# A third copy for two of a down unit's five weight blocks, and its load in three transfers

### What does this kernel compute?

```python
D_MODEL = 1024
D_FF = 4 * D_MODEL
u = jax.nn.relu(rms_norm(h, lp['norm_ffn']) @ lp['w_up'])      # (1024 -> 4096)
return h + ((u * u) @ lp['w_down']).astype(h.dtype)             # (4096 -> 1024)
```

### What was edited?

Blocks a22 and s3 (index 3 and 4 of the raw tile) move to a tile of their own, which is kept three times, with the low parts over it as before; the other three blocks stay in two copies. For the room, the high parts of a22 and s3 move to another part of the memory. A unit's load, before in two transfers (a11 and a21; a12 and a22), is now in three: a22 once p4 of unit v - 3 is done, a11 and a21 once p5 of unit v - 2 is done, a12 once p2 of unit v - 2 is done. The first two loads of the next chunk are queued at the end of a chunk's loads, which is the same place in the queue. Semaphore counts follow (48 for a load instead of 32).

```diff
@@ -2326,17 +2326,19 @@
         assert p.at <= m.b0 + 4 * 32 * T
         at = m.b0 + 4 * 40 * T
         p, q = Plan(nc, at), Plan(nc, at)
-        self.raw = [p(f"down_raw{x}", [P, 5, BANK]) for x in range(2)]
+        self.raw = [p(f"down_raw{x}", [P, 3, BANK]) for x in range(2)]
+        self.last = [p(f"down_last{x}", [P, 2, BANK]) for x in range(3)]
         self.sums = p("down_sums", [P, 2, BANK])
-        self.lo = [q(f"down_lo{x}", [P, 5, BANK], F32R) for x in range(2)]
+        self.lo = [q(f"down_lo{x}", [P, 3, BANK], F32R) for x in range(2)]
+        self.last_lo = [q(f"down_last_lo{x}", [P, 2, BANK], F32R) for x in range(3)]
         self.sums_lo = q("down_sums_lo", [P, 2, BANK], F32R)
-        self.h2 = p("down_hi2", [P, 2, BANK], F32R)
         assert p.at <= m.end
         self.w = Plan(nc, m.ot_at)("u_parts", [P, 8, HF])
         assert m.ot_at + 4 * 8 * HF <= m.ring
         p = Plan(nc, m.small + 8 * T)
         self.rl = [p(f"relu{s}", [P, 2, HF]) for s in range(2)]
         self.ms = p("mean_square", [P, 2, HF])
+        self.h2 = p("down_hi2", [P, 2, BANK], F32R)
         assert p.at <= m.small_end
         (self.relu, self.sq, self.parts, self.u_hi, self.u_lo, self.pool_done, self.dve_sums, self.w_hi, self.w_lo, self.prod, self.read,
          self.mean_done, self.y_done, self.y_out) = (sem("ff_" + x) for x in (
@@ -2358,7 +2360,7 @@
         x = v % 2
         return {"a11": (self.h1[:, 0], self.lo[x][:, 0]), "s1": (self.h1[:, 1], self.lo[x][:, 1]), "a12": (self.h1[:, 2], self.lo[x][:, 2]),
                 "s4": (self.h1[:, 3], self.sums_lo[:, 0]), "s2": (self.h1[:, 4], self.sums_lo[:, 1]),
-                "a22": (self.h2[:, 0], self.lo[x][:, 3]), "s3": (self.h2[:, 1], self.lo[x][:, 4])}[name]
+                "a22": (self.h2[:, 0], self.last_lo[v % 3][:, 0]), "s3": (self.h2[:, 1], self.last_lo[v % 3][:, 1])}[name]
 
     def produced(self, engine, v, name):
         if v >= 0:
@@ -2393,9 +2395,12 @@
 
     def load(self, sp, v):
         x = v % 2
-        for half in range(2):
-            self.produced(sp, v - 2, ("p5", "p4")[half])
-            sp.dma_start(self.raw[x][:, 2 * half:2 * half + 2, :], self.m.d_down[v][:, 2 * half:2 * half + 2, :]).then_inc(self.loaded[x], 16)
+        self.produced(sp, v - 3, "p4")
+        sp.dma_start(self.last[v % 3][:, 0, :], self.m.d_down[v][:, 3, :]).then_inc(self.loaded[x], 16)
+        self.produced(sp, v - 2, "p5")
+        sp.dma_start(self.raw[x][:, 0:2, :], self.m.d_down[v][:, 0:2, :]).then_inc(self.loaded[x], 16)
+        self.produced(sp, v - 2, "p2")
+        sp.dma_start(self.raw[x][:, 2, :], self.m.d_down[v][:, 2, :]).then_inc(self.loaded[x], 16)
 
     def sync(self, sp):
         sp.wait_ge(self.ring.product, self.base - 8)
@@ -2404,13 +2409,10 @@
             self.fetch(sp, t)
         self.load(sp, 1)
         for c in range(CHUNKS):
-            if c:
-                self.load(sp, UNITS * c)
-                self.load(sp, UNITS * c + 1)
             for t in range(2 * UNITS * c + 4, min(2 * UNITS * (c + 1) + 4, 2 * UNITS * CHUNKS)):
                 self.fetch(sp, t)
-            self.load(sp, UNITS * c + 2)
-            self.load(sp, UNITS * c + 3)
+            for v in range(UNITS * c + 2, min(UNITS * c + 6, UNITS * CHUNKS)):
+                self.load(sp, v)
         for v in range(UNITS):
             for r in range(2):
                 k = UNITS * r + v
@@ -2456,7 +2458,7 @@
             nc.scalar.activation(w1[:, 0:2, :], self.raw[v % 2][:, 0:2, :], ACT.Copy).then_inc(self.w_hi, 1)
 
         def split_a12(v):
-            act.wait_ge(self.loaded[v % 2], 32 * (v // 2) + 32)
+            act.wait_ge(self.loaded[v % 2], 48 * (v // 2) + 48)
             self.produced(act, v - 1, "p2")
             nc.scalar.activation(w1[:, 2, :], self.raw[v % 2][:, 2, :], ACT.Copy).then_inc(self.w_hi, 1)
 
@@ -2469,7 +2471,7 @@
         def split_last(v):
             act.wait_ge(self.pool_done, self.pool_count(v) + 2)
             self.produced(act, v - 1, "p4")
-            nc.scalar.activation(w2[:], self.raw[v % 2][:, 3:5, :], ACT.Copy).then_inc(self.w_hi, 1)
+            nc.scalar.activation(w2[:], self.last[v % 3][:], ACT.Copy).then_inc(self.w_hi, 1)
 
         for c in range(CHUNKS):
             for q in range(UNITS * c, UNITS * c + UNITS):
@@ -2528,10 +2530,10 @@
 
         def sum_s2(v):
             dve.wait_ge(self.pool_done, self.pool_count(v) + 1)
-            dve.wait_ge(self.loaded[v % 2], 32 * (v // 2) + 32)
+            dve.wait_ge(self.loaded[v % 2], 48 * (v // 2) + 48)
             self.produced(dve, v - 1, "p6")
-            raw = self.raw[v % 2]
-            nc.vector.tensor_tensor(self.sums[:, 1, :], raw[:, 3, :], raw[:, 4, :], ALU.add).then_inc(self.dve_sums, 1)
+            last = self.last[v % 3]
+            nc.vector.tensor_tensor(self.sums[:, 1, :], last[:, 0, :], last[:, 1, :], ALU.add).then_inc(self.dve_sums, 1)
 
         def sum_s4(v):
             self.produced(dve, v - 1, "p3")
@@ -2553,7 +2555,7 @@
 
         def split_last(v):
             dve.wait_ge(self.w_hi, 4 * v + 4)
-            nc.vector.tensor_tensor(self.lo[v % 2][:, 3:5, :], self.raw[v % 2][:, 3:5, :], self.h2[:].bitcast(F32), ALU.subtract).then_inc(self.w_lo, 1)
+            nc.vector.tensor_tensor(self.last_lo[v % 3][:], self.last[v % 3][:], self.h2[:].bitcast(F32), ALU.subtract).then_inc(self.w_lo, 1)
 
         def take(v, name, r, half):
 
@@ -2653,12 +2655,12 @@
 
         def sums(v):
             x = v % 2
-            raw = self.raw[x]
-            pool.wait_ge(self.loaded[x], 32 * (v // 2) + 32)
-            self.produced(pool, v - 2, "p7")
-            nc.gpsimd.tensor_tensor(raw[:, 4, :], raw[:, 1, :], raw[:, 0, :], ALU.subtract).then_inc(self.pool_done, 1)
+            raw, last = self.raw[x], self.last[v % 3]
+            pool.wait_ge(self.loaded[x], 48 * (v // 2) + 48)
+            self.produced(pool, v - 3, "p7")
+            nc.gpsimd.tensor_tensor(last[:, 1, :], raw[:, 1, :], raw[:, 0, :], ALU.subtract).then_inc(self.pool_done, 1)
             pool.wait_ge(self.pool_done, self.pool_count(v) + 1)
-            nc.gpsimd.tensor_tensor(raw[:, 1, :], raw[:, 1, :], raw[:, 3, :], ALU.add).then_inc(self.pool_done, 1)
+            nc.gpsimd.tensor_tensor(raw[:, 1, :], raw[:, 1, :], last[:, 0, :], ALU.add).then_inc(self.pool_done, 1)
 
         sums(0)
         pool.wait_ge(self.mean_done, 1)
```

### Where does the old version spend its time?

The page is one execution under the profiler, slowest core; times in us unless marked ns, Lnnn a source line. Parts: engine busy times, 40 slices in busy tenths (PEclk is TensorE's granted clock), DMA queues, the critical chain, the costliest instruction groups (busy, mean ns, idle before and its releaser), DMA issues.

```text
span 1417.5 us, 31057 instructions
## 1 busy us (share of the span) xinstructions
PE 1351.4 (95%) x10947; PEld 1286.1 (91%) x10947; DVE 842.1 (59%) x1663; ACT 665.9 (47%) x1585; POOL 332.4 (23%) x509
## 2 busy tenths in 40 slices
PE   7999999999999999999999999999987997987987
PEld 7888889999999999999898988999987997987987
DVE  6766565474664665755656665556784474465565
ACT  5643332565565665655445554222452452442531
POOL 0600000564554554555000000004601101101000
PEclk9999999999999999999999999999998998998998
DMA  6033222665645645655546543332421232231212
GB/s 237 27 116 98 88 69 68 192 173 162 186 143 173 179 143 173 178 161 157 170 141 214 189 155 98 117 120 90 148 90 60 92 99 74 80 105 60 76 45 76
DMA packets 110356, 177.92 MB, mean 126 GB/s; under 512 B 13185, under 2 KB 84162, under 8 KB 108482
## 3 DMA queue, kind: packets, MB, share of 16 engines
q1 hardware_dynamic: 110210, 176.05, 39.9%
HBM read 163.98 MB, written 11.89 MB: 124 GB/s over the span
## 4 chain that ended last, share of the span: by engine, by line
PE 83%; DVE 3%; DMA 2%; issue 2%; POOL 2%; ACT 1%; ACTq 0%; DVEq 0%; POOLq 0%
PE ps L1382 26%; PE ps L2693 12%; PE ps L2732 10%; PE ps L1844 9%; PE ps L1669 8%; PE ps L659 6%; DMA down_raw<-in_down 2%; PE ps L1408 2%; PE ps L725 1%; PE ps L745 1%; POOL down_raw L2659 1%; POOL down_raw L2661 1%; DVE down_lo L2543 1%; PE ps L1895 1%; PE ps L1398 1%
## 5 line engine op out<-in xcount | busy, mean ns | idle before, releaser
L1382 PE MATMUL ps<-wq_hi,ct_hi 128*128 128x260 f32 x1024 | 301.4, 294 | 1.4 <-POOL ct_lo L1064 1.4
L1382 PE MATMUL ps<-wq_hi,ct_lo 128*128 128x260 f32 x1024 | 289.5, 283 | 0.0
L1382 PE MATMUL ps<-wq_lo,ct_hi 128*128 128x260 f32 x1024 | 289.3, 283 | 0.0
L1229 DVE TENSOR_REDUCE k_sums<-k_squares 128x8 f32<-128x512 f32 (+1 forms) x256 | 175.3, 685 | 173.5 <-ACT k_squares L1127 171.1
L1064 POOL TENSOR_TENSOR ct_lo<-ct_raw,ct_hi 128x256 fp32r<-128x256 f32 x256 | 188.8, 738 | 356.4 <-ACT ct_hi L1120 196.9
L1127 ACT ACTIVATE k_squares<-ps 128x512 f32<-128x512 f32 x256 | 153.2, 598 | 169.6 <-PE ps L1382 165.5
L1382 PEld LDWEIGHTS ps<-wq_hi,ct_hi 128*128 128x128 f32 x1024 | 193.2, 189 | 4.9 <-issue 3.8
L1382 PEld LDWEIGHTS ps<-wq_lo,ct_hi 128*128 128x128 f32 x1024 | 193.1, 189 | 0.0
L1382 PEld LDWEIGHTS ps<-wq_hi,ct_lo 128*128 128x128 f32 x1024 | 192.6, 188 | 0.0
L2732 PE MATMUL ps<-u_hi,down_hi 128*128 128x260 f32 x448 | 136.6, 305 | 46.0 <-DVE down_lo L2543 38.5
L2732 PEld LDWEIGHTS ps<-u_hi,down_hi 128*128 128x128 f32 x448 | 93.0, 208 | 49.0 <-DVE down_lo L2543 40.1
(11 more groups left out here) (349 smaller groups left out, 3267.2 us busy)
## 6 DMA issues: line engine op xcount, KB each, us to landing
ct_raw<-in_ct SPq DMA_DIRECT2D x256, 144.0 KB, 2.3
c_values<-in_c SPq DMA_DIRECT2D x256, 128.0 KB, 2.4
ring_raw<-in_wmain SPq DMA_DIRECT2D x40, 512.0 KB, 4.1
ring_raw<-in_up SPq DMA_DIRECT2D x32, 512.0 KB, 3.6
down_raw<-in_down SPq DMA_DIRECT2D x32, 512.0 KB, 4.5
z_scratch<-z_staged SPq DMA_DIRECT2D x16, 268.0 KB, 4.5
z<-z_scratch SPq DMA_DIRECT2D x4, 1072.0 KB, 7.0
state_new<-in_state SPq DMA_DIRECT2D x4, 1024.0 KB, 5.0
```

Source lines behind the costliest of these rows:

```text
L1229: dve.tensor_reduce(to, k2[:, j].rearrange("p b h d -> p (b h) d"), AX.X, ALU.add).then_inc(red_done, 1)
L1382: mm = nc.tensor.matmul(k_ps[j % 2][:, f, 0:WQN], ch[:, j, r * P:(r + 1) * P], of_sequence(w, b)[:, r, f, :], start=(r == 0 and x == 0), s ...
```

### How fast was the old version?

| | |
|---|---|
| Median of three runs | 1422.05 us |
| Profiled execution | 1419.34 us, span 1417.5 us |
| TensorE matmuls busy | 1351.4 us (95%) |
| VectorE, ScalarE, GpSimd busy | 842.1, 665.9, 332.4 us |
| Down stage matmuls | 1344, first at 1048.1 us, last at 1413.7 us |
| Mean granted TensorE clock | 0.977 |
| Loads of down weights | 32 transfers of 512 KB, 4.5 us from issue to landing (median) |

### What happened to the run time?

Faster: a run takes 4.0% less time than it did.

The changed kernel took a median of 1365.23 us (four runs, 1361.67 to 1371.33); the kernel before took 1422.7 us beside it. The ratio is 0.9603, with a 95% interval of 0.9563 to 0.9643, so the change saves 57.5 us. The profiled execution took 1361.67 us, with a span of 1359.8 us and a mean granted clock of 0.999.

A forecast was written before the change was run, and what follows sets the result against it. TensorE was taken to set the time where the change acts. Removing waits and half clock gives 38.5 + 4 x 5.2 = 59 us, less 3 us for late unit 2 loads: 1366 us, range 1358 to 1379 us.

The forecast's parts named there:

- The main cause: Down stage, units 2 and 3 of each chunk: eight waits of the first product for split weights, 38.5 us in all.
- the third copy as what frees the load: Down-stage loads: a third copy lets the load start with the iteration's second product, not after its last; all eight waits go.
- the finer transfers only as a risk: Down-stage loads: three transfers in smaller rows, beside the up weights, might take about twice as long.
- The clock as a term of its own: TensorE behind the down-stage waits: matmuls at half the clock lose about 5.2 us a chunk, counted as 4 x 5.2.
- every matmul after the change pass in 0.121 us: TensorE in the down stage: at the full clock a chunk's 336 matmuls, 0.121 us each, could pass in 40.5 us.
- The deduction of 3 us: Unit 2's load in three chunks: queued behind up weights, it may land about 1 us late; 3 us off the gain.
- The margin: Down-stage loads after the change: nine products, 13.0 us, cover the 9.3 us from load to split weights.
- The way to no gain: Down stage: slower transfers and GpSimd and VectorE slowing each other bring every wait back, 1424 us; within 0.3% had 0.03.

### Why was the prediction right?

**The main cause.** Before the change, the first product of units 2 and 3 of each chunk waited eight times for its split weights, 38.5 us in all, because the second half of a unit's load could not start before the last product of the unit two before had read its place. The change lets the last two blocks, a12 and a22, start six and seven products earlier, and the load then ends before TensorE needs it: TensorE's idling in the four down stages fell from 46.0 to 7.9 us, and the same matmuls took 19.0 us less because the granted clock rose from 0.88 to 1.00. These two terms, 57.1 us, are nearly all of the measured 57.5 us (1422.7 to 1365.23 us). The prediction had both, as 38.5 and 20.8 us.

**That it takes both parts was assumed, and the runs show it.** The prediction named the third copy as what frees the load, and the finer transfers only as a risk. Against 1422.52 us for the kernel before, the three finer transfers with two copies took 1415.56 us, and three copies with a12 held back until the last product took 1414.98 us; only the third copy and an early a12 together give 1365 us. GpSimd waits for the whole load, so the block that is released last sets the chain, whichever it is. Each of the two brings 7 to 8 us, by a smaller last transfer: 32.8 and 33.0 us of waiting instead of 38.5. A third copy with two transfers, the second as early as a12's, was not run, so that three transfers are needed is not shown.

**The clock as a term of its own was right.** The prediction added 4 x 5.2 = 20.8 us for matmuls that run at 1.2 GHz (granted 0.50) behind a wait, before the clock returns to 2.4 GHz. The traces give 19.0 us. The estimate was 1.8 us too large mainly because it let every matmul after the change pass in 0.121 us, which makes 162 us for the four chunks; after the change TensorE was busy for 163.58 us, 41.56 us of it in the last chunk. With 36 unused matmuls in front of each waiting product, and the loads as late as before, the kernel took 1405.2 us and its down stages ran at a granted clock of 1.00: 17.3 us came back although the work grew and the weights came no sooner. So the half clock follows TensorE's idling. The Trainium skill, page "TensorE: Matmul & The Clock Gate", section "HAM oscillation — how this bites in real kernels", describes the same thing: a loop in which each transfer is waited for falls back to the slow clock again and again and pays for it each time. The traces here agree: before the change the granted clock is 0.50 behind each of the eight waits, of 4.4 to 5.3 us. Behind the gaps of 2.0 us at the chunks' starts it is 1.00 before and after the change, but not always: in both runs that load a12 later, the first of these gaps has 0.50 behind it.

**The deduction of 3 us was wrong.** The prediction expected unit 2's load, which queues behind a transfer of up weights in three chunks, to come 1 us late in each, and took 3 us off the gain. In chunk 2 of the changed kernel the last transfer of that load, GpSimd's first sum and VectorE's split of p1's weights are these rows (start, duration, queue or engine):

```profile
1231.72 0.42 SPq L2403 DMA_DIRECT2D down_raw<-in_down  x1
...
1237.58 2.08 POOL L2661 TENSOR_TENSOR down_last<-down_raw 128x512 f32<-128x512 f32 x1 [57.25 <-DMA down_raw<-in_down]
...
1242.16 1.23 DVE L2545 TENSOR_TENSOR down_lo<-down_raw,down_hi 128x1024 fp32r<-128x1024 f32 x1
```

The load is late, with 5.9 us from the last issue to GpSimd's start against 5.0 us for unit 3, but VectorE was done with p1's weights at 1243.4 us, and TensorE came to them at 1243.9 (13.0 us after it went on at 1230.92). So the lateness was there and its cost was zero. The deduction made up for the 2 us by which the clock term was too large; that the predicted 1366 us is closer to the measured 1365.23 than its terms were is luck.

**The margin was read from durations that do not hold side by side.** The prediction set a chain of 9.3 us (the transfer, GpSimd's two sums, ScalarE's and VectorE's splits, as they took before the change) against 13.0 us of products. In unit 3 of chunk 2 of the changed kernel the last transfer needed 5.0 us to GpSimd's start behind the other two, and GpSimd's two sums 4.07 us instead of 2.6, so that 12.1 us passed from its issue to the split weights. There was room all the same: with a12's transfer held back by two products more (2.9 us) the kernel took 1367.38 us (ratio 0.9606, interval 0.959 to 0.9622, which holds the change's 0.9603). What comes last before p1 now is the split of the last two blocks of the unit before, whose high parts still have a single place and wait for p4. It leaves about 0.8 us.

**The way to no gain did not come about.** The prediction's way to 1424 us was that three smaller transfers take about twice as long, and that GpSimd and VectorE slow each other, until every wait is back. The last transfer reached GpSimd after 5.0 us, and after 5.9 us beside the up weights, not after twice the 4.46 us. GpSimd and VectorE do slow each other: GpSimd's two sums rose from means of 1275 and 1272 ns to 1630 and 1594 ns in the down stages, and a VectorE split of 1.22 us took 1.87 and 1.97 us beside them. The chain that ended last even runs over VectorE for 5.8 us in chunk 2, but this costs TensorE next to nothing: its matmuls wait for VectorE's results for 0.8 us in all in the down stages after the change, where 0.6 us stood before.

### What carries over to other kernels?

A load in several parts, on which one consumer waits, is there only when its latest part is: list for each part which product frees its place, and give the extra copy to the late one and a wait of their own to the others, because here either alone left most of the wait. Price a recurring TensorE wait with the slow matmuls that follow it, which cost half as much again here (19 us beside 38 us). And before a margin is read from "weights ready" against "product starts", look which of the several waits ended last; here it was another buffer's, not the load's.

### What was not expected of the hardware?

Extra matmuls made the kernel faster: 288 of them, unread, took it from 1422.52 to 1405.2 us, with a granted clock of 1.00 in the down stages instead of 0.88, as was forecast for that run.

A transfer of 256 KB that is issued behind 768 KB of others reached GpSimd 5.0 us after its issue; issued 2.9 us later, it needed 2.9 us. Holding it back cost GpSimd 0.7 us there. Over units 2 and 3 of the first three chunks it was 4.1 to 6.0 us against 2.9 to 3.2.

In the down stages a sum on GpSimd takes 1.27 us alone and up to 2.37 us beside VectorE. The Trainium skill, page "SBUF — State Buffer", section "Who interferes with whom", says that a VectorE instruction with two inputs in SBUF contends with a GpSimd instruction that reads SBUF, through a shared read interface, and that the order of issue decides which of the two is held up. The rows agree: both kinds of operation are of that form, and while a 1.83 and a 2.16 us sum ran on GpSimd, VectorE's split of the sums took 1.87 us instead of 1.22. The order shows too: a GpSimd sum that began at 1253.00 us, before VectorE's split at 1253.29, took 1.30 us and the split 2.09; the next sum, begun at 1254.38 while that split ran, took 2.16.
